# Group norm sums of a chunk in the PSUM bank of the next chunk's transposed B

**Profile.** How to read it: one execution, slowest core, us unless ns; L and a number is a source line. 1 busy time by engine, 2 the same in 40 slices (tenths; PEclk the granted TensorE clock), 3 DMA queues, 4 the chain that set the end, 5 groups by cost and what they waited for, 6 DMA issues and landing times.

```text
span 3686.0 us, 59770 instructions; the slowest of 8 cores (3659.8 to 3686.0 us)
## 1 busy us (share of the span) xinstructions
PE 3504.2 (95%) x22207; PEld 1762.7 (48%) x22207; DVE 1721.5 (47%) x3530; ACT 1498.0 (41%) x2638; POOL 815.3 (22%) x996
## 2 busy tenths in 40 slices
PE   5999999899999999999999999999999999999998
PEld 2554445544444445454445544455444444455443
DVE  3232226758575843323223222375676666432333
ACT  4221206656565653213213111265565656432232
POOL 1110111433433340101101001024252524200000
PEclk9999999999999999999999999999999999999999
DMA  8898995676666454868847757444757654445353
GB/s 155 149 144 154 146 152 143 169 224 219 202 215 186 167 132 112 136 107 134 136 83 122 132 115 150 88 143 134 246 189 228 193 183 138 126 92 90 51 130 85
DMA packets 139493, 543.83 MB, mean 148 GB/s; under 512 B 17712, under 2 KB 19408, under 8 KB 137168
## 3 DMA queue, kind: packets, MB, share of 16 engines
q0 software_dynamic: 54560, 230.81, 38.3%
q1 hardware_dynamic: 84656, 309.20, 25.4%
HBM read 717.43 MB, written 91.05 MB: 219 GB/s over the span
## 4 chain that ended last, share of the span: by engine, by line
PE 74%; DVE 8%; ACT 7%; DMA 5%; issue 4%; POOL 1%; DVEq 0%; SPq 0%; POOLq 0%; ACTq 0%
PE psum L514 74%; DMA ws<-ffn_w_gu 4%; ACT L511 1%; DVE n_tmp L502 1%; ACT E L511 1%; ACT Rb L511 1%; ACT n_tmp L511 1%; DVE E L502 1%; DVE xdt L493 1%; ACT psum L511 1%; POOL m L493 1%; DVE vT L493 1%; DVE x L502 1%; ACT P L511 0%; DVE sT L493 0%
## 5 line engine op out<-in xcount | busy, mean ns | idle before, releaser
L514 PE MATMUL psum<-P,ws 128*128 128x512 bf16 x5120 | 1155.6, 382 | 45.0 <-DMA ws<-ffn_w_gu 15.5
L514 PE MATMUL psum<-Q,ws 128*128 128x512 bf16 x5120 | 1150.8, 382 | 34.6 <-DVE vT L493 12.2
L514 PEld LDWEIGHTS psum<-P,ws 128*128 128x128 bf16 x5120 | 494.1, 98 | 625.1 <-issue 77.2
L514 PEld LDWEIGHTS psum<-Q,ws 128*128 128x128 bf16 x5120 | 493.8, 98 | 611.7 <-issue 60.2
L493 DVE TENSOR_TENSOR hid<-f_sg,psum 128x512 bf16<-128x512 f32 (+1 forms) x440 | 267.0, 607 | 900.0 <-PE psum L514 852.9
L514 PE MATMUL psum<-hid,wdq 128*128 128x512 bf16 (+1 forms) x3520 | 651.0, 347 | 0.0
L511 ACT ACTIVATE f_sg<-psum 128x512 f32<-128x512 f32 (+1 forms) x440 | 233.3, 531 | 810.2 <-PE psum L514 809.7
L514 PEld LDWEIGHTS psum<-hid,wdq 128*128 128x128 bf16 x3520 | 314.2, 98 | 329.9
L502 DVE SCALAR_TENSOR_TENSOR x<-psum,modT,x 128x512 f32<-128x512 f32 x192 | 143.9, 750 | 477.8 <-PE psum L514 477.8
L493 POOL TENSOR_TENSOR E<-t_ac,Rb 128x512 f32<-128x512 f32 x136 | 140.7, 1058 | 363.6 <-DVE t_de L493 340.4
L511 ACT ACTIVATE n_tmp<-x 128x512 f32<-128x512 f32 x216 | 133.6, 624 | 210.4 <-DVE x L502 176.6
(11 more groups left out here) (211 smaller groups left out, 3481.1 us busy)
## 6 DMA issues: line engine op xcount, KB each, us to landing
ws<-wscr SPq DMA_DIRECT2D x336, 512.0 KB, 4.6
ws<-ffn_w_gu POOLq DMA_DIRECT2D x176, 512.0 KB, 10.1
wdq<-ffn_w_down POOLq DMA_DIRECT2D x64, 704.0 KB, 8.5
ws<-w_ada POOLq DMA_DIRECT2D x72, 512.0 KB, 7.4
Rb<-ascr SPq DMA_DIRECT2D x64, 512.0 KB, 5.3
wscr<-w_in POOLq DMA_DIRECT2D x50, 512.0 KB, 13.2
xscr<-x SPq DMA_DIRECT2D x32, 512.0 KB, 7.5
x<-xscr SPq DMA_DIRECT2D x32, 512.0 KB, 7.2
```

What stands on the lines that cost most here:

```text
L514: self.put(self.e.matmul(out, lhsT=lhsT, rhs=rhs, start=start, stop=stop), name, key)
```

**Starting point.**

| what | before |
|---|---|
| time, median of 3 runs | 3692.01 us (lowest 3691.4) |
| profiled execution: its time, its span | 3687.7 us, 3686.0 us |
| TensorE matmul busy (PE) | 3504.2 us (95%) |
| VectorE busy (DVE) | 1721.5 us (47%) |
| ScalarE busy (ACT) | 1498.0 us (41%) |
| GpSimd busy (POOL) | 815.3 us (22%) |
| chain that ended last, largest shares | PE 74%, DVE 8%, ACT 7%, DMA 5% |

**Reference program.**

```python
def group_rmsnorm(x, g, n_groups):
    shp = x.shape
    xf = x.astype(jnp.float32).reshape(shp[:-1] + (n_groups, shp[-1] // n_groups))
    r = lax.rsqrt(jnp.mean(xf * xf, axis=-1, keepdims=True) + EPS)
    return (xf * r).reshape(shp).astype(x.dtype) * g
...
    y, s_new = ssd_scan(xh, dt, a,
                        bs.reshape(bsz, L, SSD_GROUPS, SSD_STATE),
                        cs.reshape(bsz, L, SSD_GROUPS, SSD_STATE), s_ssm)
    y = y.astype(x.dtype) + xh * ssd_d[:, None]
    y = y.reshape(bsz, L, SSD_INNER) * jax.nn.silu(z)
    y = group_rmsnorm(y, ssd_norm, SSD_GROUPS)
    y_ssd = y @ w_out_ssd                                                   # (B,L,D)
```

**Patch.** The sums of a prompt chunk are written to bank 5, and their two readers read them there. The sums of the samples (f1, f2), one set for each layer, keep bank 4. No step is moved. The wait of `bank` follows: the sums wait for the last reader of bank 5 and not of bank 4, and the next writer of bank 5 waits for the scaling.

```diff
-        def group_norm(name, key, free):
-            bank(4, *free)
-            gp = pb(4).rearrange("p (g f) -> p g f", g=4)
+        def group_norm(b, name, key, free):
+            bank(b, *free)
+            gp = pb(b).rearrange("p (g f) -> p g f", g=4)
             for g in range(4):
                 for q in range(2):
                     pe.mm(gp[:, g, :], ones_b[:], y_sq[:, 2 * g + q, :], q == 0, q == 1, *((name, key) if g == 3 and q else ()))
...
                 elif step == "g":
                     pe.wait_ge("sq", (it[1], 1))
-                    group_norm("pgn", it[1], ("yn", (it[1], 1)))
+                    group_norm(5, "pgn", it[1], ("yn", (it[1], 1)))
                 elif step == "f1":
                     pe.wait_ge("sqS", it[1])
-                    group_norm("pgnS", it[1], ("ynS", it[1]))
+                    group_norm(4, "pgnS", it[1], ("ynS", it[1]))
...
-        def gn_rstd(pname, name, key):
+        def gn_rstd(b, pname, name, key):
             ac.wait_ge(pname, key)
-            ac.act(pb(4), pb(4), AF.Ln, name + "1", key, bias=EPS)
+            ac.act(pb(b), pb(b), AF.Ln, name + "1", key, bias=EPS)
             ac.wait_ge(name + "1", key)
-            ac.act(pb(4), pb(4), AF.Exp, name, key, scale=-0.5)
+            ac.act(pb(b), pb(b), AF.Exp, name, key, scale=-0.5)
...
-        def normed(src, dst, l, name, key):
+        def normed(b, src, dst, l, name, key):
             for m in range(8):
-                ve.stt(dst(m), src[:, m, :], vecsT[:, m, V_SSDN(l):V_SSDN(l) + 1], pb(4, 128, 128 * (m // 2)), ALU.mult, ALU.mult, *((name, key(m // 4)) if m % 4 == 3 else ()))
+                ve.stt(dst(m), src[:, m, :], vecsT[:, m, V_SSDN(l):V_SSDN(l) + 1], pb(b, 128, 128 * (m // 2)), ALU.mult, ALU.mult, *((name, key(m // 4)) if m % 4 == 3 else ()))
```

More of the change, by code:

```diff
@@ L1377, in act_program @@
                 elif step == "g":
-                    gn_rstd("pgn", "ga", it[1])
+                    gn_rstd(5, "pgn", "ga", it[1])
                 elif step == "f0":
@@ L1384, in act_program @@
                 elif step == "f1":
-                    gn_rstd("pgnS", "gaS", it[1])
+                    gn_rstd(4, "pgnS", "gaS", it[1])
                 elif step == "qa":
@@ L1775, in dve_program @@
                     ve.wait_ge("ga", c)
-                    normed(yg, lambda m: sz(l)[:, m, 128 * ci:128 * ci + 128], l, "yn", lambda h: (c, h))
+                    normed(5, yg, lambda m: sz(l)[:, m, 128 * ci:128 * ci + 128], l, "yn", lambda h: (c, h))
                 elif step == "f0":
@@ L1784, in dve_program @@
                     ve.wait_ge("gaS", l)
-                    normed(ySacc, lambda m: szs(l)[:, m, :], l, "ynS", lambda h: l if h else (l, 0))
+                    normed(4, ySacc, lambda m: szs(l)[:, m, :], l, "ynS", lambda h: l if h else (l, 0))
                 elif step == "qc":
```

**Forecast.** The prediction took TensorE, busy for 95% of the span, to bound the kernel. Six waits, each shorter by 0.68 us, gave 4.1 us less and a forecast of 3688 us, with a range of 3681 to 3698 us.

**After the run.** Change in run time: -0.23%.

The changed kernel takes 3684.28 us against 3692.81 us for the kernel before, medians of 16 runs each. The ratio is 0.9977, with a 95% interval of 0.9969 to 0.9984; of 3692.8 us that is 8.5 us less, between 5.9 and 11.4. It is a small gain, but one clear of noise, and about twice the 4.1 us that the prediction's sum had.

What follows compares the result with a forecast made beforehand.

Steps and rivals of the forecast that it cites:

- the prediction's sum: TensorE's waits ahead of the group norm sums: six waits, each shorter by 0.68 us, give 4.1 us, about 0.1% of the time.
- the wait would pass from VectorE's second read of the transposed x (xd) to ScalarE's copy of the transposed B (Btok): Group norm sums: they wait for Btok instead of xd, so 0.68 of the 1.92 us shown goes.
- the matmuls stay the same in number and size: Whole kernel: matmuls, squares, Ln, Exp and VectorE's scaling keep their number and size; no time change given for them.
- nothing is to be had in the other chunks: Sums of other chunks: they start without a wait at 902.32, xd done at 901.86, Btok at 902.25; no gain.
- the next chunk's state product behind the scaling costs nothing: New wait in bank 5: costs nothing, as the y product just ahead already waits for masked scores written after the scaling.
- The way to slower: 24 group norms with a next chunk: Btok ends 0.39 us after xd, 9.4 us in all, giving 3701 us.

**Why the prediction was right, and why its sum was half the gain.**

The time lies in the range of 3681 to 3698 us, and on the forecast side, but 4.1 us had been reckoned and 8.5 us came. That the range held it is owed to its width of 17 us, not to the sum. The main cause of the gain is the earlier end of six waits of TensorE, at the first group norm of tiles 1 to 3 in each layer. It gives in two ways: 4.5 us less waiting (10.5 to 6.0 us, mean of the cores), and 2.95 us less at half clock behind the two longest of the waits, both in tile 3. When the sums stayed in the new bank but were made to wait for VectorE's second read of the transposed x again, the time went back to 1.0005 (0.9994 to 1.0016) of the kernel before.

- **That the wait would pass from VectorE's second read of the transposed x (xd) to ScalarE's copy of the transposed B (Btok), and keep a part of itself: right.** It was predicted that 0.68 us goes at each of the six places, because the sums wait for ScalarE's copy now, and it ends earlier there. In tile 3 the wait went from 2.17 to 1.48 us, which is 0.69; over the six places 4.5 us went where 4.1 were predicted.
- **That the matmuls stay the same in number and size, so that the waits are the whole sum: this step failed.** Their number and size are the same, but not their duration. A term for the clock was missing. Behind the wait of 2.17 us in tile 3 the granted clock fell to 0.50 (1.2 GHz), on the profiled execution in 9 of 16 cases (8 cores, 2 layers), and 8 matmuls took 3.02 to 3.50 us in place of 1.89. Behind 1.48 us it did not fall in any of 16. With 4 useless matmuls put into the old wait, and the sums starting no earlier, the clock held in all 16 cases, and the time was 0.999 (0.9979 to 1.0001) of the kernel before. The prediction looked at the length of the waits alone, and not at the clock in the stretches behind them, which the trace of the kernel before held: 0.66 and 0.50 behind this wait. The Trainium skill, TensorE: Matmul & The Clock Gate, section "What's actually happening", says that the gate follows how busy the array has lately been and has two levels; these stretches agree, with 1.00 and 0.50, and with a clock that held where useless matmuls filled a part of the wait.
- **That nothing is to be had in the other chunks: right.** In the second chunk of a tile Btok still ends after xd. The stretch from the first to the second sums of tile 1 went from 20.97 to 21.05 us and the next one from 19.17 to 19.11, so that about 0.02 us is lost.
- **That the next chunk's state product behind the scaling costs nothing: right.** No wait of that kind appears among TensorE's waits; the matmuls that do wait for the scaling wait 3.4 us in 3 times in each layer, before and after alike.
- **The way to slower, that Btok's end 0.39 us after xd would hold up the sums at each of 24 group norms: it came only in a small part.** The waits on Btok that the list shows stand at the 6 places and nowhere else; in the second chunk of a tile the sums follow the end of Btok by 0.15 us where it was 0.07, which is 0.08 us and not 0.39.

In the sum, eight stretches of TensorE's time hold these places: six that end at the sums behind a wait, and two in tile 3 from the first chunk's sums to the second's. In one profiled execution of each kernel they lose 8.1 us in the mean over the cores, of 8.5 us measured; the remaining 0.4 is well inside the interval of 5.9 to 11.4 us. Of the 8.1 us, 4.5 are the waits and 2.95 the half clock behind them. The other 0.6 lies in tile 3 ahead of the wait, where an earlier stretch of half clock had reached into the samples' own group norm sums in 7 of 16 cases before (1.06 us in place of 0.61) and in 3 of 16 after (0.85 to 1.06 us); that the change brought this is not shown.

**What to carry to other kernels.**

Where a short piece of work borrows a buffer, look for one whose last reader is done earliest at that step, and reckon the gain by the end of the new reader, not by the length of the old wait. Behind each wait of TensorE that is to be shortened, read the granted clock too: where the clock fell behind the wait of 2.17 us, the matmuls that followed cost another 1.0 to 3.7 us. Where such a wait cannot be shortened, matmuls that nobody needs, placed inside it, can keep the clock up, as 4 of them did here, with the kernel no slower (0.999).

**What the runs showed of the hardware that had not been expected.**

- The same wait of 2.17 us, in one execution of one program, was followed by a fall of the clock on some cores and not on others (9 of 16), and not by chance alone: the clock fell in all 9 cases in which the samples' own group norm sums ahead of the wait had run at full clock (0.61 to 0.65 us), and in none of the 7 in which an earlier fall had reached into them (1.06 us). With the old wait put back into the changed kernel it was 8 of 9 and none of 7.
- One fall can go with another. In six cases 8 matmuls took 3.34 to 3.50 us in place of 1.89, the later wait on another of VectorE's reads of PSUM (vT) was 2.01 to 2.04 us in place of 1.71, the clock fell a second time, and the stretch took 24.6 us against 20.97. In three cases 8 matmuls took 3.02 to 3.19 us, the later wait shrank to 1.02 or 1.03 us, no second fall came, and the stretch took 21.97 or 21.98.
- Behind idle times of 1.48 us (sums in bank 5), 1.31 (with the useless matmuls) and 1.11 (sums in bank 7) ahead of the same sums, the stretch was 20.97 to 21.07 us in both layers: no fall (all 8 cores; for bank 7, the four cores at a mean clock of 0.99).
